# Two of eight slabs of two modulation parts multiplied on TensorE, and the second FFN's first input tiles made before its last square

**Trace summary.** One profiled execution on the slowest core, in us unless ns is written; L12 is line 12 of the kernel. 1 busy time (PEld: TensorE's weight loads), 2 busy tenths in 40 slices (PEclk: granted clock), 3 DMA queues, 4 the chain that ended last, 5 costly groups with the idle time before them and its releaser, 6 DMA issues. The chain is left out here.

```text
span 2624.9 us, 31827 instructions
## 1 busy us (share of the span) xinstructions
PE 2544.7 (97%) x12221; PEld 2148.4 (82%) x12221; DVE 1872.7 (71%) x3424; ACT 975.8 (37%) x1313; POOL 565.8 (22%) x431
## 2 busy tenths in 40 slices
PE   5999899999999999999999999999999998999997
PEld 3887699899999888888888887888887655788886
DVE  7997889898994778888888897554333776544423
ACT  3233333336774333333333335322223443432221
POOL 0000155451001444444433341000011211000000
PEclk8999999999999999999999999999999999999999
DMA  7522544746667999999999993222233311222231
GB/s 289 177 89 94 197 131 134 152 149 220 233 236 260 311 328 333 333 330 334 347 395 388 389 390 118 97 96 96 97 98 109 95 52 48 88 97 97 97 99 46
DMA packets 165878, 503.14 MB, mean 192 GB/s; under 512 B 17312, under 2 KB 60960, under 8 KB 163936
## 3 DMA queue, kind: packets, MB, share of 16 engines
q1 hardware_dynamic: 102320, 304.60, 34.0%
q0 software_dynamic: 39648, 140.30, 15.5%
q10 hardware_dynamic: 23760, 56.22, 5.9%
HBM read 458.15 MB, written 42.89 MB: 191 GB/s over the span
## 5 line engine op out<-in xcount | busy, mean ns | idle before, releaser
L348 PE MATMUL bank<-h_hi,w_hi 128*128 128x512 f32 (+1 forms) x2336 | 874.2, 374 | 21.8 <-DVE h_lo L1170 9.7
L350 PE MATMUL bank<-h_hi,w_lo 128*128 128x512 f32 (+1 forms) x2336 | 857.2, 367 | 0.0
L349 PE MATMUL bank<-h_lo,w_hi 128*128 128x512 f32 (+1 forms) x2336 | 856.8, 367 | 0.0
L1135 DVE TENSOR_TENSOR w_lo<-raw,w_hi 128x1024 fp32r<-128x1024 f32 x423 | 519.4, 1231 | 371.3 <-ACT w_hi L731 368.3
L731 ACT CAST w_hi<-raw 128x1024 fp32r<-128x1024 f32 x480 | 502.4, 1049 | 623.9 <-PE bank L350 565.6
L348 PEld LDWEIGHTS bank<-h_hi,w_hi 128*128 128x128 f32 x2336 | 441.7, 189 | 86.3 <-issue 22.1
L349 PEld LDWEIGHTS bank<-h_lo,w_hi 128*128 128x128 f32 x2336 | 441.4, 189 | 52.7 <-issue 1.0
L350 PEld LDWEIGHTS bank<-h_hi,w_lo 128*128 128x128 f32 x2336 | 440.5, 189 | 53.0
L348 PE MATMUL bank<-w_hi,act_hi 128*128 128x512 f32 x768 | 303.4, 395 | 3.1 <-DVE act_lo L1451 2.7
L350 PE MATMUL bank<-w_hi,act_lo 128*128 128x512 f32 x768 | 299.5, 390 | 0.0
L349 PE MATMUL bank<-w_lo,act_hi 128*128 128x512 f32 x768 | 299.3, 390 | 0.0
(11 more groups left out here) (242 smaller groups left out, 2750.6 us busy)
## 6 DMA issues: line engine op xcount, KB each, us to landing
raw<-expert_u_dram SPq DMA_DIRECT2D x128, 512.0 KB, 4.8
raw<-expert_v_dram SPq DMA_DIRECT2D x128, 512.0 KB, 8.3
raw<-ffn_gate_up_dram SPq DMA_DIRECT2D x88, 512.0 KB, 3.2
raw<-w_in_dram SPq DMA_DIRECT2D x52, 512.0 KB, 3.3
raw<-ada_w_dram SPq DMA_DIRECT2D x48, 512.0 KB, 5.3
g_scratch<-stage ACTq DMA_DIRECT2D x12, 2048.0 KB, 6.8
g_tile<-g_scratch SPq DMA_DIRECT2D x16, 1536.0 KB, 17.0
raw<-ffn_down_dram SPq DMA_DIRECT2D x44, 512.0 KB, 3.3
```

What stands on the lines that cost most here:

```text
L348: te.matmul(out, a_hi, b_hi, start=start, stop=False)
L349: te.matmul(out, a_hi, b_lo, start=False, stop=False)
L350: te.matmul(out, a_lo, b_hi, start=False, stop=stop).then_inc(sm["blocks"], 1)
L1135: ve.tensor_tensor(w_lo[:, k % SPLIT_SLOTS, :], raw[:, i % RAW_SLOTS, :], w_hi[:, k % SPLIT_SLOTS, :].bitcast(F32), ALU.subtract).then_inc ...
```

**Starting point.**

| | before |
|---|---|
| median of 3 runs, us | 2625.41 (2622.77 to 2629.4) |
| the profiled execution's own time, us | 2626.74 |
| its span, us | 2624.9 |
| PE busy, us (share) | 2544.7 (97%) |
| DVE busy, us (share) | 1872.7 (71%) |
| ACT busy, us (share) | 975.8 (37%) |
| mean granted TensorE clock | 0.989 |

**Computes.**

```python
def first_block(x, c, ada_w, ada_b, norm1_g, ...):
    c_act = jax.nn.silu(c)
    for l in range(DEPTH):                                   # DEPTH = 1
        mod = c_act @ ada_w[l] + ada_b[l]                    # (1, 1024) @ (1024, 6 * 1024)
        shift1, scale1, gate1, shift2, scale2, gate2 = [
            m[:, None, :] for m in jnp.split(mod, N_MOD, axis=-1)]
        h = rmsnorm(x, norm1_g[l]) * (1.0 + scale1) + shift1
        proj = h @ w_in[l] + b_in[l]
        ...
    return rmsnorm(x, final_g)

def swiglu(x, w_gate, w_up, w_down):
    return (jax.nn.silu(x @ w_gate) * (x @ w_up)) @ w_down

def second_block(x, ...):
    ...
        x = x + token_mixer(rmsnorm_2(x, mix_norm[layer]), ..., w_out[layer], ...)
        x = x + 0.5 * swiglu(rmsnorm_2(x, ffn2_norm[layer]), ffn2_w_gate[layer], ffn2_w_up[layer], ffn2_w_down[layer])
    return rmsnorm_2(x, final_norm)
```

**Change tried.** Slabs 2 and 5 of each of the first two parts (stream places 2, 5, 10 and 13) are no longer taken by VectorE. TensorE multiplies each straight from `raw` by a column of `c_act`, eight products of 128 x 128 by one column, into columns of its own of the part's PSUM bank: slab 2 of part 0 between the third and the fourth sum of squares, slab 5 of part 0 behind the last, slabs 2 and 5 of part 1 between the two `ada_sum`. The slot of such a slab is free when TensorE has used it. `modulate` adds the three groups of columns in three instructions instead of one for these parts. VectorE does slabs 0 to 8 instead of 0 to 10 ahead of the first reciprocal. In the second FFN's input, ScalarE makes the first two `h_hi` tiles before the last square, VectorE makes the first `h_lo` before it adds the last tile of x, and the last sum of squares comes behind the fifth `h_lo`. Two semaphores are added and two unused ones dropped.

```diff
@@ -61,6 +61,8 @@
 IN_ORDER = list(range(4, 12)) + list(range(4)) + list(range(12, 28))
 POOL_AT = 4
 ADA_ORDER = (0, 1, 2, 5, 3, 4)
+ADA_ON_PE = (2, 5)
+ADA_SHARED = 2
 QK_PAIRS = [(c, 4 + c) for c in range(4)] + [(8 + c, 12 + c) for c in range(4)]
 COPY_LAG = 4
 HOT_SLOTS = 3
...
@@ -300,6 +302,17 @@
     n_slabs = len(raw_of)
     w_of = {i: k for k, i in enumerate(raw_of)}
     on_pool = set(range(slab_of["query", 1], slab_of["up", UP_PER_HEAD * HEADS + 2]))
+    def ada_shared(part, k):
+        return part < ADA_SHARED and k in ADA_ON_PE
+
+    def ada_by_pe(part, k):
+
+        return sum(ada_shared(s, j) for s in range(part + 1) for j in range(KT if s < part else k))
+
+    def ada_by_dve(part, k):
+        return KT * part + k - ada_by_pe(part, k)
+
+    ada_raw = {}
     lo_event, raw_free, n_ada, n_lo = {}, {}, 0, {"w_lo_dve": 0, "w_lo_pool": 0}
     for i in range(len(stream)):
         if i in w_of:
@@ -307,8 +320,10 @@
             n_lo[name] += 1
             lo_event[w_of[i]] = raw_free[i] = (sm[name], n_lo[name])
         else:
+            part, k = divmod(n_ada, KT)
             n_ada += 1
-            raw_free[i] = (sm["ada_step"], n_ada)
+            raw_free[i] = (sm["ada_pe"], ada_by_pe(part, k) + 1) if ada_shared(part, k) else (sm["ada_step"], ada_by_dve(part, k) + 1)
+            ada_raw[part, k] = i
 
     by_turns = [slab_of[key, n] for key, n in (("in", 4), ("query", 0), ("gate_up0", 0), ("out2", 0), ("gate_up1", 0))]
     blocks_of = [2 * DT if stream[i][1] == "down" else SLAB for i in raw_of]
@@ -366,10 +381,22 @@
                     three(bank[:], w_hi[:, kk % SPLIT_SLOTS, cut], w_lo[:, kk % SPLIT_SLOTS, cut], a_hi[:, kt, :], a_lo[:, kt, :],
                           kt == 0, kt == KT - 1)
 
+        def ada_slab(s, k):
+
+            if k == ADA_ON_PE[0]:
+                claim(turn, "ada", s, sm["mod"], s + 1)
+            i, at = ada_raw[s, k], KT * (1 + ADA_ON_PE.index(k))
+            pe.wait_ge(sm[f"raw_in{i % RAW_SLOTS}"], 16 * (i // RAW_SLOTS + 1))
+            pe.wait_ge(sm["c_act"], 1)
+            for n in range(KT):
+                a = te.matmul(banks_of["ada", s][:, at + n:at + n + 1], raw[:, i % RAW_SLOTS, n * P:(n + 1) * P], c_act[:, k:k + 1],
+                              start=True, stop=True)
+            a.then_inc(sm["ada_pe"], 1)
+
         def ada_sum(s):
-            bank = claim(turn, "ada", s, sm["mod"], s + 1)
+            bank = banks_of["ada", s] if s < ADA_SHARED else claim(turn, "ada", s, sm["mod"], s + 1)
             pe.wait_ge(sm["const_in"], 80)
-            pe.wait_ge(sm["ada_step"], KT * (s + 1))
+            pe.wait_ge(sm["ada_step"], ada_by_dve(s + 1, 0))
             for n in range(KT):
                 a = te.matmul(bank[:, n:n + 1], ada_acc[:, s % 2, n * P:(n + 1) * P], ones[:, 0:1], start=True, stop=True)
             a.then_inc(sm["ada_sum"], 1)
@@ -384,6 +411,8 @@
             bank = claim(turn, "norm", 0, sm["norm_root"], 1)
             pe.wait_ge(sm["const_in"], 80)
             for k in range(1, KT):
+                if k == 4:
+                    ada_slab(0, 2)
                 pe.wait_ge(sm["square"], k + 1)
                 te.matmul(bank[:], ones[:], sq[:, k % 2, :], start=k == 1, stop=False).then_inc(sm["square_add"], 1)
             te.matmul(bank[:], ones[:], sq_sum[:], start=False, stop=True).then_inc(sm["norm_sum"], 1)
@@ -393,7 +422,10 @@
 
 
         first_norm_ones()
+        ada_slab(0, 5)
         ada_sum(0)
+        ada_slab(1, 2)
+        ada_slab(1, 5)
         ada_sum(1)
 
 
@@ -1092,11 +1124,14 @@
         ac.wait_ge(sm["gain_f"], 1)
         for n in range(KT):
             ahead(slab_of["out2", n])
-            ac.wait_ge(sm["x_att"], n + 1)
-            square(5, n)
+            if n < KT - 1:
+                ac.wait_ge(sm["x_att"], n + 1)
+                square(5, n)
+        ac.wait_ge(*done_slab("out2", KT - 1))
         for k in range(KT):
-            if k == 0:
-                ac.wait_ge(*done_slab("out2", KT - 1))
+            if k == 2:
+                ac.wait_ge(sm["x_att"], KT)
+                square(5, KT - 1)
             se.activation(h_hi[:, k, :], x[:, k, :], ACT.Copy, scale=col("ffn2_norm_2", k)).then_inc(sm["h_hi"], 1)
         swiglu(1)
         norm_root(6, rstd)
@@ -1111,6 +1146,8 @@
         def ada_step(i):
             s, k = divmod(n_ada_done[0], KT)
             n_ada_done[0] += 1
+            if ada_shared(s, k):
+                return
             w, acc, c = raw[:, i % RAW_SLOTS, :], ada_acc[:, s % 2, :], c_act[:, k:k + 1]
             v.wait_ge(sm[f"raw_in{i % RAW_SLOTS}"], 16 * (i // RAW_SLOTS + 1))
             v.wait_ge(sm["c_act"], 1)
@@ -1119,7 +1156,7 @@
                     v.wait_ge(sm["ada_sum"], s - 1)
                 ve.tensor_scalar(acc, w, c, None, ALU.mult).then_inc(sm["ada_step"], 1)
             else:
-                v.wait_ge(sm["ada_step"], KT * s + k)
+                v.wait_ge(sm["ada_step"], ada_by_dve(s, k))
                 ve.scalar_tensor_tensor(acc, w, c, acc, ALU.mult, ALU.add).then_inc(sm["ada_step"], 1)
 
         def ahead(u):
@@ -1143,8 +1180,12 @@
         def modulate(s):
             part = ADA_ORDER[s]
             v.wait_ge(sm["ada_sum"], s + 1)
-            ve.tensor_tensor(mod[:, part * KT:(part + 1) * KT], banks_of["ada", s][:, 0:KT], col("ada_b", part * KT, KT),
-                             ALU.add).then_inc(sm["mod"], 1)
+            out, shares = mod[:, part * KT:(part + 1) * KT], 1 + len(ADA_ON_PE) if s < ADA_SHARED else 1
+            for j in range(shares):
+                if j:
+                    v.wait_ge(sm["mod_add"], 2 * s + j)
+                a = ve.tensor_tensor(out, banks_of["ada", s][:, j * KT:(j + 1) * KT], out if j else col("ada_b", part * KT, KT), ALU.add)
+                a.then_inc(sm["mod_add" if j + 1 < shares else "mod"], 1)
 
         def invert(n, out):
             v.wait_ge(sm["norm_root"], n + 1)
@@ -1174,7 +1215,7 @@
         v.wait_ge(sm["cols_in"], 16)
         v.wait_ge(sm["c_sig"], 1)
         ve.tensor_tensor(c_act[:], c_act[:], col("c", 0, 8), ALU.mult).then_inc(sm["c_act"], 1)
-        ada_only(11)
+        ada_only(9)
         invert(0, rstd)
         ada_only(13)
         modulate(0)
@@ -1671,10 +1712,14 @@
         for n in range(KT):
             ahead(slab_of["out2", n])
             v.wait_ge(*done_slab("out2", n))
-            ve.tensor_tensor(x[:, n, :], banks_of["out2", n][:], x[:, n, :], ALU.add).then_inc(sm["x_att"], 1)
-        last_square(5)
-        for k in range(KT):
+            if n < KT - 1:
+                ve.tensor_tensor(x[:, n, :], banks_of["out2", n][:], x[:, n, :], ALU.add).then_inc(sm["x_att"], 1)
+        scaled_rest(4, 0, col("ffn2_norm_2", 0))
+        ve.tensor_tensor(x[:, KT - 1, :], banks_of["out2", KT - 1][:], x[:, KT - 1, :], ALU.add).then_inc(sm["x_att"], 1)
+        for k in range(1, KT):
             scaled_rest(4, k, col("ffn2_norm_2", k))
+            if k == 4:
+                last_square(5)
         swiglu(1)
         invert(6, rstd)
         v.wait_ge(sm["norm_inv"], 7)
```

More of the change, by code:

```diff
@@ L112, in semaphores @@
             sm[name] = ctx.enter_context(nc.semaphore(name))
-    semaphores("cols_in const_in x_in0 x_in1 pool_w_in keys_in table_in att_in bias_out chunk_out0 chunk_out1 g_in0 g_in1 g_in2 out_done")
+    semaphores("cols_in const_in x_in0 x_in1 pool_w_in keys_in table_in att_in bias_out chunk_out0 chunk_out1 g_in0 g_in1 out_done")
     semaphores(" ".join(f"gelu_kept{i}" for i in range(GELU_SLOTS)))
@@ L122, in program @@
     semaphores("w_hi w_lo_dve w_lo_pool blocks")
-    semaphores("c_sig c_act ada_step ada_sum mod gains")
+    semaphores("c_sig c_act ada_step ada_pe ada_sum mod_add mod gains")
     semaphores("square square_add square_last norm_sum norm_root norm_inv scaled h_hi h_lo both_g rstd_mm rstd_col")
@@ L131, in program @@
     semaphores("q_out h_mm h_tok scores route soft_e soft gated sel_mm sel_t gate_tok hot_dve hot_mm staged")
-    semaphores("gelu weighed act_hi act_lo row_used dot_gelu dot_weight y_zero y_act y_dve y_turn bias_mm bias_row x_peer gain_f")
+    semaphores("gelu weighed act_hi act_lo row_used dot_gelu dot_weight y_act y_dve y_turn bias_mm bias_row x_peer gain_f")
     semaphores("ffn_g ffn_silu ffn_u ffn_m f_hi f_lo x_ffn x_norm v_out qk_out lam lam_exp score_mm biased neg_max prob "
```

**Estimate beforehand.** TensorE was taken as 97% busy, but VectorE and the loads as the limit at the start. Savings of 0.9 (start) and 1.2 us (FFN) took 2625.4 to about 2623.5, with half the clock's part doubtful 2624 us, range 2619 to 2630.

**After the run.** Run time stayed within half a per cent, up by 0.28%.

The changed kernel takes 2632.31 us (median of 8 runs, 2631.61 to 2635.32) against 2625.01 us before (8 runs, 2622.64 to 2629.4): the ratio is 1.0028, with a 95% interval of 1.0019 to 1.0037, so 7.3 us slower. The profiled execution has a span of 2631.4 us against 2624.9.

What follows compares the result with a forecast made beforehand.

Steps and rivals of the forecast that it cites:

- the term for the held loads: Start: ninth load some 8 us later, twelfth held until slab 5 at about 30 us; DMA engines fall idle.
- VectorE's saved steps: Start: four steps of about 1.3 us taken off VectorE; the saved 5.3 us become waiting.
- the norm's delay: Start: one group of eight TensorE products, 1.84 us at full clock, delays the norm.
- If it keeps full clock, the first pair regains about 2 us: Start, 27 to 38 us: with TensorE busier and full clock kept, the first pair of projections regains about 2 us.
- The FFN term: Between "out2" and the second FFN: high half starts at the end of "out2", first matmul follows, 1.2 us saved.
- The strongest way to slower: Start: held loads cost more than a few us and VectorE, 90% busy through the convolution, never makes it up: 2634 us.
- Slower by over 0.3%: Whole kernel: the outcome of a time over 0.3% above before, chance 0.06.
- within 0.3%: Whole kernel: the outcome of a time within 0.3% of before, chance 0.88.

**Why the prediction was wrong.**

The main cause of the 7.3 us (2632.31 against 2625.01): loads were held. The ring has six slots and its loads go out in one fixed order, so the ninth can't go before the third slab's slot is free, nor the twelfth before the sixth's. The change gave both slabs to TensorE, which reached the third behind the start-up wait and three sums of squares, and the sixth behind the last sum. Its products ended at 25.06 and 31.26 us; from 20 to 26 us the DMA engines moved 0 GB/s, where they had moved about 410; and the third slab of the projection was rounded at 45.61 us instead of 38.23. The first projection matmul came 6.45 us late (51.03 against 44.58), TensorE is busy for nearly all of the rest, and nothing gave that back.

Three kernels bear on it. With no products at all but two loads held, the first projection matmul came at 55.32 us and the kernel took 2636.19 us against 2624.82. With all slabs on VectorE and all of its steps ahead of the reciprocal it came at 41.54 us (2624.01 us against 2626.66); with that same order of VectorE's steps, all the products of the change, and the slots freed soon after the slabs landed, at 43.00 us (2628.08 us, ratio to before 1.0005, 0.9995 to 1.0015). So where no load is held for long, products, additions and a later norm cost 1.46 us at that matmul; in the order of the change the cost was 6.45 us. The 5.0 us between are the late slots, together with what a late norm costs where VectorE still has steps behind it; no run parts these two. Two more orders only moved the hold: with the products of part 0 ahead of all sums of squares the matmul came at 50.17 us (2633.29 us), and with VectorE also doing eleven slabs ahead of the reciprocal at 48.08 (2632.44 us); both had a later norm and another gap in the loads.

The step that failed is the size of the term for the held loads. The prediction named the mechanism (the ninth load some 8 us later, the twelfth held by the sixth slab, the DMA engines idle, VectorE's saved steps turned into waiting) and then had the first normed tile, the first input of the projection, only 1.3 us later; it was 6.4 us later (48.62 against 42.18). Its 1.3 us are less than the 1.84 us that it gave for the norm's delay alone, so as far as the working is written down the held loads had nothing in the sum. The trace divides the 6.4 us so: the reciprocal started 2.25 us later, VectorE then waited 3.5 us for slabs (1.27, 0.97 and 1.23) where it had waited for none, and the four more additions took some 0.7 us. What went wrong in the working:

- The ninth load was put at about 23 us. The products ended at 25.06, and the slab was in use only at 29.01, 3.95 us later. In the kernel before, with up to six loads under way, VectorE waited less than 0.4 us for each slab from 13 to 25 us.
- The sum followed VectorE's steps. The chain that ends last is that of the loads: behind the release of the twelfth at 31.26 us the queue hardly paused (a DMA share of 1.02 from 38.2 to 44.5 us), and the slabs were used as they landed, at 38.07 by TensorE, 39.32 by VectorE, 44.34 and 45.61 by ScalarE. The queue before had some slack, a DMA share of 0.68 from 27.2 to 38.2 us, which is 3.5 us; the changed kernel's idle time, 6.9 us in the stretch from 17.5 to 27.2 us alone (share 0.29), is more than that.
- The norm was later by 2.2 us (its root began at 29.62 us instead of 27.38), near the 1.84 us for one group of products that the prediction had seen. The saved steps could not make up for it: all four lay ahead of the reciprocal, where VectorE had waited 2.93 us before.

"If it keeps full clock, the first pair regains about 2 us": it did not keep it. TensorE was busy 8.76 of the 11 us from 27.2 us on, and the granted clock fell to 0.50, the 1.2 GHz level, between 33 and 34 us and stayed there until about 54 us; the second sum took 3.57 us as before. The projection got a small part back (the lag shrank from 6.45 to 5.6 us by 212 us), since matmuls of full speed came 2.7 us after its first and not 4.9.

The FFN term was right: 1.2 us forecast, 3.05 to 1.87 us of waiting in the trace; that part alone gave a median 1.0 us lower, within the noise.

"The strongest way to slower": held loads that VectorE never makes up, at 2634 us. It is what happened, at 2632 us. "Slower by over 0.3%" had a chance of 0.06. The loss is 0.28%, so "within 0.3%", with 0.88, came true, but by luck: it was meant for a gain of about 1.4 us, and the range of 2619 to 2630 us didn't hold the time. The row on which the price of a held load rests, a DMA share of 1.03 from 17.5 to 27.2 us, was in the prediction's own hands.

What stays open is the difference between the first matmul and the whole. The times of the kernel with the slots freed soon lie 4.1 us above those of the kernel with all slabs on VectorE ahead of the reciprocal (2628.1 and 2624.0), where the traces give 1.5 us at the first matmul and 2.9 us at 212 us; and the kernel with part 0's products ahead of the sums of squares and eleven slabs ahead of the reciprocal has a lag of 3.5 us at the first matmul, 5.5 us in its span and 7.6 us in its median, as large as that of the changed kernel with its 6.45 us. So the new work may cost more in the whole than its 1.5 us at the first matmul. Part of it goes with the clock, which falls for a few microseconds behind short pauses in places that differ from trace to trace: the timed runs of the changed kernel have a mean granted clock of 0.9869, those of the kernel before 0.9893 (22 runs), and among the runs of one kernel 0.001 less goes with some 1.9 us more. By an estimate from these, over 4 us of the loss go along with the lower clock, the longer slow stretch at the start among them; whether the change causes the rest of these falls was not tested.

**What to carry to other kernels.**

In a ring that is filled in a fixed order, who frees a slot, and when, matters more than who does the work: give a slab to an engine only if that engine will reach it about when it lands, and look at each place of the ring for what stands ahead of it in its consumer's program. Work taken off an engine ahead of a wait that it has anyway gains nothing. Where the DMA share is near 1.0 ahead of a deadline, price every microsecond of idle queue at nearly one microsecond of delay: here gaps of about 6, 12, 8 and 4 us went with first matmuls 6.5, 10.7, 5.6 and 3.5 us late (the changed kernel; two loads held; part 0's products ahead of the sums of squares; the same with eleven slabs ahead of the reciprocal), though a later norm had a part in all but the second. When a variant that should free the queue doesn't help, look for the next gap in the DMA traffic before giving the theory up: here the lock moved from one engine to the other, twice. And when a control changes the order of an engine's steps too, run that order alone: here it was worth 3.0 us.

**What the runs showed of the hardware.**

- TensorE begins slow, though the profile's column says otherwise. The same products of a slab (eight of 128 x 128 by one column) took 3.57 us at 13.3 and 17.6 us in the kernel with part 0's products ahead of the sums of squares, and 1.84 us at 29.4 us in the changed kernel, while the granted clock is given as 1.00 for all these stretches. By the Trainium skill, "TensorE: Matmul & The Clock Gate", Part 1, the engine stands at 1.2 GHz by default after idling; the ratio of 1.94 agrees with the two levels, and the column before the first change of level does not show it.
- Products of one column keep the profile's PE busy (8.76 of 11 us) and did not keep the clock: it fell between 33 and 34 us in the changed kernel, in the midst of them.
- A queue that has stopped needs time to deliver again: the first slab after a stop of 6 us was in use 3.95 us after its slot came free (25.06 to 29.01) in the changed kernel, and 3.4 us after its release (36.7 to 40.12) behind the second stop of the kernel with two loads held.
